# Sample stage of a two-layer hybrid decoder step: token values reach the partitions by transfers, outputs trail the projection tiles

## The diff under test

The broadcast of the token values by TensorE is gone. The 8 rows of values are written once to a DRAM tensor, and GpSimd issues a transfer per token that reads one row into all 128 partitions of one of two SBUF buffers; VectorE reads it there instead of from PSUM. The masking of the values by VectorE is gone too. TensorE now computes the values' transposes after tile 32, then tiles 33 to 35, and the output of token n after tile 36 + n, in one of four PSUM banks. The outputs of the last token thus come after tile 43, where four tiles used to follow them. The second buffer lies over rows that the chunk stage needs, so these rows are first written to DRAM, and each chunk's part is fetched by a transfer instead of a GpSimd copy. Buffers for the table pieces move, so that one weight block (`blk`) is loaded after the stage instead of with the small inputs.

```diff
         top[0] = PN
         RW = H_SSD * P_SSD + H_SSD + H_RET * D_RET
         tk_s = take((RW,))
-        rm_s = take((RW,))
+        bc_s = [take((RW,))]
         st_s_t = [take((H_SSD, P_SSD)) for _ in range(RING)]
         sr_s_t = [take((H_RET, D_RET)) for _ in range(RING)]
         ab_s = take((H_SSD,))
         sdt = take((H_SSD,))
+        BC_LATE = top[0]
         rows_kept = take((4, T))
+        top[0] = BC_LATE
+        bc_s.append(take((RW,)))
 
         R_CUM, R_NCUM, R_DT, R_TE = range(4)
 
@@ -225,8 +228,10 @@
         hT_flat = hT.rearrange("p k t -> p (k t)")
         chunk_in = [take((KT * 128,)), hT_flat[:, 4 * T:4 * T + KT * 128]]
         chunk_out = hT_flat[:, 6 * T:6 * T + KT * 128]
-        sample_in = [chunk_in[0], AR[:, 40 * T + KT * 128:40 * T + 2 * KT * 128]]
-        sample_out = AR[:, 40 * T:40 * T + KT * 128]
+        sample_in = [chunk_in[0], AR[:, 42 * T:42 * T + KT * 128]]
+        sample_out = blk.rearrange("p a b -> p (a b)")
+        row_vals = [nc.dram_tensor(f"row_vals{l}", (H_SSD, 4, SEQ), F32, kind="Internal").ap() for l in range(DEPTH)]
+        tok_vals = [nc.dram_tensor(f"tok_vals{l}", (NS, RW), F32, kind="Internal").ap() for l in range(DEPTH)]
 
         top[0] = 0
         room = [take((4096,))]
...
                     pool.dma_start(st_s_t[b], s_ssd[l, n]).then_inc(ld_s[b], 16)
                     pool.dma_start(sr_s_t[b], s_ret[l, n]).then_inc(ld_s[b], 16)
 
+                def spread(n):
+                    pool.dma_start(bc_s[n % 2], tok_vals[l][n:n + 1, :].to_broadcast([128, RW])).then_inc(ld_bc[n % 2], 16)
+
+                pool.dma_start(row_vals[l], rows_kept[0:H_SSD, :, 0:SEQ]).then_inc(rows_out, 16)
                 for n in range(RING):
                     load_state(n)
                 for b in range(2):
@@ -517,20 +527,32 @@
                     apart(pool)
                 load_one(0, sample_in)
                 load_one(1, sample_in)
+                pool.wait_ge(s_tk, l + 1)
+                pool.dma_start(tok_vals[l], tk_s[0:NS, :]).then_inc(tok_out, 16)
+                pool.wait_ge(rows_out, 16 * (l + 1))
+                pool.wait_ge(tok_out, 16 * (l + 1))
+                apart(pool)
+                spread(0)
+                spread(1)
                 for n in range(NS):
                     store_one(n, sample_out)
                     if n + 2 < TURN_SAMPLE:
                         load_one(n + 2, sample_in)
-                    if n + RING < NS:
-                        load_state(n + RING)
+                    if n + 2 < NS:
+                        pool.wait_ge(s_new, l * NS + n + 1 + 1)
+                        spread(n + 2)
+                    if 1 <= n and n + RING - 1 < NS:
+                        load_state(n + RING - 1)
+                pool.wait_ge(r_one, 64 * (l * TURN_ONE + TURN_SAMPLE))
+                apart(pool)
+                pool.dma_start(blk[:, :, :], wblk[l]).then_inc(ld_blk, 16)
                 pool.wait_ge(ck_0, l + 1)
                 apart(pool)
                 for i in range(TURN_SAMPLE, TURN_SAMPLE + 2):
                     load_one(i, chunk_in)
                 for c in range(NCH):
                     pool.wait_ge(ck_seg, 4 * (l * NCH + c) + 1)
-                    rows = hT[0:H_SSD, 0:4, 0:SEQ].rearrange("p i (c j) -> p i c j", j=CH)
-                    pool.tensor_copy(crow[0:H_SSD, :, :], rows[:, :, c, :]).then_inc(ck_r, 1)
+                    pool.dma_start(crow[0:H_SSD, :, :], row_vals[l][:, :, c * CH:(c + 1) * CH]).then_inc(ck_r, 16)
                     for i in range(TURN_SAMPLE + max(2 * c - 1, 0), TURN_SAMPLE + 2 * c + 1):
                         store_one(i, chunk_out)
...
@@ -679,40 +701,40 @@
                                       P[:, t0 + i, hs(h)], start=True, stop=True)
                         last.then_inc(rot_p, 1)
 
-                pe.wait_ge(act_x, 16 * l + 16 + 1)
-                pe.wait_ge(rot_x, 8 * l + 8 + 1)
-                pe.wait_ge(dt_r, l + 1)
-                for i in range(8):
-                    pe.transpose(PS[0:NS, 4 + i // 4, (i % 4) * 128:(i % 4 + 1) * 128], P[:, XBC + i, SEQ:T], ident)
-                for i in range(4):
-                    pe.transpose(PS[0:NS, 6, i * 128:(i + 1) * 128], P[:, KV + 4 + i, SEQ:T], ident)
-                for i, r in enumerate((R_DT, R_CUM)):
-                    last = pe.transpose(PS[0:NS, 7, i * H_SSD:(i + 1) * H_SSD], row(r)[:, SEQ:T], C[0:H_SSD, K_ID:K_ID + H_SSD])
-                last.then_inc(s_t, 1)
-
-                with pe.Fori(0, NS // RING) as i:
-                    for s in range(RING):
-                        n = l * NS + i * RING + s
-                        pe.wait_ge(s_rm, n + 1)
-                        pe.wait_ge(s_new, n + 1)
-                        one = C[0:NS, K_ONE:K_ONE + 128]
-                        for g in range(2):
-                            mm(PS[:, 4 + g, :], one, rm_s[0:NS, g * 512:(g + 1) * 512], start=True, stop=True)
-                        mm(PS[:, 6, :], one, rm_s[0:NS, D + H_SSD:RW], start=True, stop=True)
-                        pe.wait_ge(s_ye, n + 1)
-                        mm(PS[:, 7, 0:H_SSD], one, rm_s[0:NS, D:D + H_SSD], start=True, stop=True).then_inc(s_bc, 1)
-                        project(i + 8, s)
-                        pe.wait_ge(s_new, n + 1 + 1)
-                        cur = bass.ds(i * RING + s + SEQ, 1)
-                        for j in range(8):
-                            mm(PS[:, 7, H_SSD + j:H_SSD + j + 1], st_s_t[s][:, 2 * j:2 * j + 2, :], P[:, XBC + 10 + j // 4, cur],
-                               start=True, stop=True, skip_group_check=True)
-                        for h in range(H_RET):
-                            last = mm(PS[:, 7, H_SSD + 8 + h:H_SSD + 9 + h], sr_s_t[s][:, h, :], P[:, Q + h, cur],
-                                      start=True, stop=True, skip_group_check=True)
-                        last.then_inc(s_y, 1)
-                for s in range(RING):
-                    project(10, s)
+                def token_values():
+
+                    pe.wait_ge(act_x, 16 * l + 16 + 1)
+                    pe.wait_ge(rot_x, 8 * l + 8 + 1)
+                    pe.wait_ge(dt_r, l + 1)
+                    for i in range(8):
+                        pe.transpose(PS[0:NS, 4 + i // 4, (i % 4) * 128:(i % 4 + 1) * 128], P[:, XBC + i, SEQ:T], ident)
+                    for i in range(4):
+                        pe.transpose(PS[0:NS, 6, i * 128:(i + 1) * 128], P[:, KV + 4 + i, SEQ:T], ident)
+                    for i, r in enumerate((R_DT, R_CUM)):
+                        last = pe.transpose(PS[0:NS, 7, i * H_SSD:(i + 1) * H_SSD], row(r)[:, SEQ:T], C[0:H_SSD, K_ID:K_ID + H_SSD])
+                    last.then_inc(s_t, 1)
+
+                def sample_outputs(n):
+
+                    b, o = n % RING, 4 + n % RING
+                    pe.wait_ge(s_new, l * NS + n + 1 + 1)
+                    if n >= RING:
+                        pe.wait_ge(s_ye, l * NS + n - RING + 1 + 1)
+                    for j in range(8):
+                        mm(PS[:, o, j:j + 1], st_s_t[b][:, 2 * j:2 * j + 2, :], P[:, XBC + 10 + j // 4, SEQ + n:SEQ + n + 1],
+                           start=True, stop=True, skip_group_check=True)
+                    for h in range(H_RET):
+                        last = mm(PS[:, o, 8 + h:9 + h], sr_s_t[b][:, h, :], P[:, Q + h, SEQ + n:SEQ + n + 1],
+                                  start=True, stop=True, skip_group_check=True)
+                    last.then_inc(s_y, 1)
+
+                project(8, 0)
+                token_values()
+                for s in range(1, RING):
+                    project(8, s)
+                for n in range(NS):
+                    project(9 + n // RING, n % RING)
+                    sample_outputs(n)
                 pe.wait_ge(pj_free, tile0 + 1 + NT + 2)
                 pe.wait_ge(s_ye, NS * (l + 1) + 1)
...
@@ -797,6 +819,7 @@
                     last.then_inc(ck_st, 1)
 
                 pe.wait_ge(ck_ye, 2 * NCH * (l + 1) + 1)
+                pe.wait_ge(ld_blk, 16 * (l + 1))
                 for n in range(8):
                     i, j = n // 2, n % 2
...
                     apart(act)
                 group_loop(7, 8, ACT.Silu, mixin)
 
-                with act.Fori(0, NS // RING) as i:
-                    own.restart()
-                    for s in range(RING):
-                        n = l * NS + i * RING + s
-                        take_tile(i + 8, s, ACT.Silu, mixin)
-                        act.wait_ge(s_y, n + 1)
-                        A(P[:, Y_SSD:Y_SSD + 12, bass.ds(i * RING + s + SEQ, 1)], PS[:, 7, H_SSD:H_SSD + 12].unsqueeze(2), ACT.Copy).then_inc(s_ye, 1)
-                        act.dma_start(o_ssd_s[l, i * RING + s], st_s_t[s].rearrange("p a b -> p (a b)")).then_inc(st_s[s], 16)
-                        act.dma_start(o_ret_s[l, i * RING + s], sr_s_t[s].rearrange("p a b -> p (a b)")).then_inc(st_s[s], 16)
```

(75 more changed lines are left out.)

## The program it belongs to

```python
def chunked_scan(q, k, v, log_a, s0):
    ...
    chunk_states = jnp.einsum('bzjgn,bzjgrp->bzgrnp', k, v * to_end[..., None])
    chunk_decay = jnp.exp(cum[:, :, -1])
    def carry(s, inp):
        cs, cd = inp
        return s * cd[..., None, None] + cs, s
    ...
    y_inter = jnp.einsum('bzign,bzgrnp->bzigrp', q, s_in) * jnp.exp(cum)[..., None]
...
y, s = chunked_scan(cm, bm, xs * dt[..., None], log_a, s0...)          # SSD
y, s = chunked_scan(q, k, v, log_a, s0...)                             # retention
```

## The kernel as it stood

| | value |
|---|---|
| median of 3 runs | 4379.08 us (4376.9 to 4392.37) |
| span of the profiled execution | 4385.2 us |
| TensorE matmul busy | 4052.1 us, 92% |
| VectorE busy | 2883.7 us, 66% |
| ScalarE busy | 648.7 us, 15% |
| GpSimd busy | 1678.6 us, 38% |
| data moved | 1213.75 MB, mean 277 GB/s |

### One profiled run, no edit

How to read it: one execution, slowest core, us unless ns; L and a number is a source line. 1 busy time by engine, 2 the same in 40 slices (tenths; PEclk the granted TensorE clock), 3 DMA queues, 4 the chain that set the end, 5 groups by cost and what they waited for, 6 DMA issues and landing times. The chain is left out here.

```text
span 4385.2 us, 47443 instructions
## 1 busy us (share of the span) xinstructions
PE 4052.1 (92%) x17030; PEld 3035.9 (69%) x17030; DVE 2883.7 (66%) x5990; ACT 648.7 (15%) x1103; POOL 1678.6 (38%) x1926
## 2 busy tenths in 40 slices
PE   8999788999999997989899998799999999899897
PEld 6877677855556656777678777688555566487775
DVE  4742464399999973666557425644999999556665
ACT  1200430111113310000012014201111133100000
POOL 2421114423334444555434211243233344445652
PEclk9988889999999999999999878999999999999998
DMA  6964229968888997999779532499788899979994
GB/s 251 346 219 136 77 82 319 339 247 308 307 302 313 373 398 275 345 332 344 262 254 346 182 125 62 136 321 315 267 309 298 291 347 372 393 278 341 334 348 180
DMA packets 399148, 1213.75 MB, mean 277 GB/s; under 512 B 43024, under 2 KB 125040, under 8 KB 398320
## 3 DMA queue, kind: packets, MB, share of 16 engines
q0 software_dynamic: 202880, 689.81, 44.4%
q1 hardware_dynamic: 142128, 474.39, 29.8%
q10 hardware_dynamic: 53952, 47.19, 3.2%
HBM read 974.27 MB, written 236.97 MB: 276 GB/s over the span
## 5 line engine op out<-in xcount | busy, mean ns | idle before, releaser
L866 PE MATMUL PS<-hT,AR 128*128 128x392 f32 x4096 | 1374.5, 496 | 12.2 <-ACT AR L1106 8.1
L866 PEld LDWEIGHTS PS<-hT,AR 128*128 128x128 f32 x4096 | 778.5, 192 | 570.1 <-issue 17.2
L909 PE MATMUL PS<-AR 128*128 128x264 f32 x4096 | 943.5, 392 | 109.4 <-DVE xT L1579 73.0
L909 PEld LDWEIGHTS PS<-AR 128*128 128x128 f32 x4096 | 784.0, 193 | 268.7 <-DVE xT L1579 97.1
L644 PE MATMUL PS<-hT,ring 128*128 128x260 f32 x3840 | 899.3, 399 | 14.9 <-DVE hT L1173 10.2
L644 PEld LDWEIGHTS PS<-hT,ring 128*128 128x128 f32 x3840 | 763.0, 199 | 143.9 <-issue 11.8
L1196 DVE STREAM_TRANSPOSE AR<-AR 128x1024 f32<-128x1024 f32 x240 | 293.6, 1237 | 468.4 <-DMA AR<-u_tab 319.6
L564 POOL DMA_INDIRECT AR<-v_tab,AR x312 | 351.1, 1125 | 645.2 <-DVE AR L1541 552.7
L1579 DVE TENSOR_TENSOR xT<-xT,PS 128x264 f32<-128x264 f32 x512 | 202.9, 425 | 357.8 <-PE PS L909 357.8
L1541 DVE SCALAR_TENSOR_TENSOR AR<-AR 128x1024 f32<-128x1024 f32 x308 | 395.1, 1283 | 20.0 <-DMA AR<-v_tab,AR 2.8
L564 POOL DMA_INDIRECT ring<-v_tab,AR x200 | 228.4, 1142 | 439.1 <-DVE AR L1541 412.9
(11 more groups left out here) (268 smaller groups left out, 3590.2 us busy)
## 6 DMA issues: line engine op xcount, KB each, us to landing
AR<-u_tab SPq DMA_DIRECT2D x64, 2048.0 KB, 12.9
AR<-v_tab SPq DMA_DIRECT2D x64, 2048.0 KB, 13.0
AR<-u_tab POOLq DMA_DIRECT2D x248, 512.0 KB, 6.4
u_rows<-AR POOLq DMA_DIRECT2D x448, 256.0 KB, 6.2
ring<-w SPq DMA_DIRECT2D x152, 512.0 KB, 6.3
hidden<-AR SPq DMA_DIRECT2D x64, 784.0 KB, 15.1
gates<-AR ACTq DMA_DIRECT2D x12, 2816.0 KB, 33.8
AR<-gates SPq DMA_DIRECT2D x64, 528.0 KB, 13.6
```

The source lines that it names most:

```text
L866: last = mm(PS[:, i % 4, 0:SIDE], U[j % 2][:, e, k, :], hT[:, k, T - SIDE:T], start=(k == 0), stop=(k == KT - 1))
L909: last = mm(PS[:, d % 4, 0:DENSE], V[b][:, e, d * 128:(d + 1) * 128], W[b][:, e, :], start=(e == 0), stop=(e == TG - 1))
```

## Timing with the edit

The edit saved 2.3% of the run time.

The changed kernel takes 4283.16 us (median; 4270.11 to 4289.45) against 4379.2 us before: 96 us less, ratio 0.9772, 95% interval [0.9754, 0.9791]. The forecast was 4293 us, range 4262 to 4330 us.

The account below looks back on a forecast made before the run. TensorE was taken to set the sample stage's pace, busy 172.81 of 183 us. Removals 46, added path -8, clock +5 gave 43 us a layer, 86 for both: 4379 - 86 = 4293 us, range 4262 to 4330 us.

Parts of the forecast that it names:

- The broadcasts' own time: Sample stage, TensorE: removing the broadcast matmuls takes 22.9 + 12.8 + 3.4 = 39.1 us off each layer.
- The waits of 3.7 and 3.3 us: Sample stage, TensorE, each layer: the 3.7 us wait for masked values and 3.3 us idle ahead of the transposes go.
- The clock: Sample stage projection matmuls, 448 against 399 ns: full speed worth 19 us a layer; about 5 counted, since one-column outputs stay.
- The exposed store of the last state and the rows by transfer: Before the chunk stage: store after tile 43 adds 5.2 us, fetching rows by transfer 2 to 3; 8 us a layer taken.
- The values' transfers hidden: Sample stage: 0.8 MB transfers run during tiles 33 to 36, hidden; VectorE and transfers up to four tokens ahead of TensorE.
- The feared chain of transfers: Sample stage: transfers per token chain up, 24 us a token instead of 12, kernel about 4400 us; slower by over 0.5%: 0.03.

## Review

### Why the prediction was right, and where it missed

The main cause is that TensorE no longer multiplies the 8 rows of token values by ones to spread them. It was the engine that set the pace of the sample stage (172.81 of 183 us busy), and nothing replaced that work on it. With those matmuls alone put back into the changed kernel it took 4365.1 us: 82.0 of the 96 us came back. They had cost twice: by their own time, and by the clock that fell with them.

- **The broadcasts' own time: right, slightly too large.** I took 22.9 + 12.8 + 3.4 = 39.1 us a layer off. These are sums of busy times of matmuls that overlap at their ends; from the start of each broadcast to the start of the tile behind it, the first layer shows 35.5 us.
- **The waits of 3.7 and 3.3 us: right.** Both are gone from the trace.
- **The clock: the step that failed.** I argued that the one-column output matmuls stay, so the clock would give back about 5 us of the possible 19 us a layer. The 12 tiles of the first layer went from 105.5 to 88.2 us, 17.3 us gained. (The 19 us came from the mean over the whole kernel, which holds slow tiles itself; at 7.1 us for each of the 12 tiles 20 us would be possible.) I had named no cause for the low clock and so charged it to what stays. It belonged to what was removed: with 8-row matmuls put back and TensorE busy without a break, the granted clock was 0.76 and tiles took 8.7 to 10.3 us; with the same columns on 128 rows it was 0.90, most tiles took 7.26 us, and the kernel was 39.4 us faster (4325.7 against 4365.1 us). These two kernels multiply different values as well, so that the rows are the likely reason and not a proven one. The page "TensorE: Matmul & The Clock Gate" of the Trainium skill, section "What's actually happening", says that the gate goes by how busy the array has been of late. The trace agrees that work and not a fixed setting moves it, but both runs were busy for all of the stretch and had different clocks, so busy time as the profile counts it doesn't foretell the clock here.
- **The exposed store of the last state and the rows by transfer: right in sum, wrong in its parts.** I took 8 us a layer, 5.2 us for the store and 2 to 3 us for the rows of the chunk stage; the wait ahead of the chunk stage rose from 6.0 to 15.1 us, 9.1 us more. The store takes 6.2 us from the start of its issue, 5.7 us from the end; but a copy by VectorE that used to stand in its place (1.2 us, 2.0 us with the idle time around it) is gone, so VectorE begins to prepare the chunk stage only 4.6 us later after TensorE's last matmul than before. The transfer of the rows takes 5.3 us against 0.7 us for the copy by GpSimd before, so 4.5 us more. GpSimd issues it behind two table loads of 512 KB each, and the median transfer of these rows in the whole kernel lands in 2.0 us; that the loads are what holds up the first one wasn't tested.
- **The values' transfers hidden: right, but only by the new order, and not by the lead that I gave as the reason.** I said that VectorE and the transfers would run up to four tokens ahead of TensorE. There are two buffers for the values, and a transfer waits for the update of the token two before it; in the trace the states are ready 1.3 to 13.8 us before TensorE's output, little more than one turn of 10.2 us at most. I also gave the order no price beyond the 3.3 us of the transposes. With the broadcasts gone and the order of before, TensorE waited 16.5 and 16.1 us for the first output of the two layers and the kernel took 4317.9 us: removing the broadcasts is worth 65 us on its own, and the order another 35 us once the values come by transfer.
- **The feared chain of transfers stayed short.** The way to a slower kernel was that the transfers of each token queue up behind one another and hold a token for 24 us. A token's turn takes about 10.2 us ((383.87 - 312.64) / 7), by TensorE's timeline. Links of the chain are in the trace: GpSimd stood up to 11.5 us for the store of a state, and ScalarE 13.8 us for the store of a turned table piece. The DMA engines went to 0.85 in this stretch, and TensorE was still busy for all of it.

The sum in us for two layers by what was measured in the first: 2 x (35.5 + 7.0 + 17.3 - 9.1) = 101 us, beside 103 us between the profiled executions and 96 us between the medians. The forecast of 86 us was low because of the clock. Its other terms missed by less and in part cancelled: the broadcasts gave 3.6 us a layer less than forecast, and the wait ahead of the chunk stage cost 1.1 us more.

### What to carry to other kernels

Spreading a few rows over all partitions by a matmul with ones cost TensorE more than its columns here (82 us in the whole kernel, against 43 us for as many columns with 128 rows): look at the granted clock and at the length of an unchanged tile nearby before pricing the removal. When a transfer takes over such work, its first round trip must be covered by independent tiles; here it left TensorE idle for 16 us a layer where it was not. And what is moved behind the last tile shows in full at the next stage: look at which store or fetch the next stage waits for.

### What was unexpected on the hardware

- The granted clock was lower inside stretches without any idle time on TensorE: 0.76 with 8-row matmuls between the tiles, 0.90 with 128-row ones of the same columns, 0.95 with none. In the 128-row run it was mostly the extra matmuls that ran slow (4.3 to 4.4 us in six of the first layer's eight turns, 2.7 us in the other two) and not the tiles.
- The store of 8 x 1552 token values, 50 KB, took 9.5 to 10.0 us to land. By the Trainium skill, page "DMA: Bandwidth & Descriptors", section "Anatomy of one DMA — SWDGE (gpsimd) path", a transfer costs about 2.0 us plus its bytes at 436 GB/s, which would be 2.1 us as an estimate. Here GpSimd had just issued 4 MB of state and table loads ahead of it, and the DMA engines moved 294 GB/s in that stretch (276.0 to 312.6 us); that it queues behind them is argued from the order of issue and wasn't tested.
- A wait removed from the end of a stage can be given back within the stage: with the outputs ahead of the tiles the wait was 6.8 us shorter in the first layer, and the stage only 0.5 us, with four slow tiles instead of two. In the second layer, with two slow tiles instead of three, the wait was 5.0 us and the stage 5.9 us shorter.
